# Memory values of the next layer computed at four layer boundaries of block 1, and a norm's factors one weight tile later

## The edit

Block 1 of the new kernel makes the memory values of a later layer at four more boundaries: after the cross attention and after the ffn, for both layers. At l = 0 these are the two halves of the values of block 1, l = 1; at l = 1 those of block 2, l = 0. The source of each half (the memory times the gain, as high and low parts) is made beside the output product ahead of the boundary ("mem_parts"), in tensors of its own or in the upper half of the idle source buffer. The second latent attention then has half of the memory keys as background (17 steps of background become 9), the other half of the keys goes to the mixer's boundary of that layer, and the dilated attention of block 2 has no values left (20 steps become 14). The latents and the squares of the heads move from the values' tensor to others, so that the values can be written early. Apart from that, a product with a norm, more than four tiles and no head norms runs its roots after tile 3 and its rows within tile 4, where it had them after tile 2 and within tile 3; its first outputs leave then. The rest of the diff threads the new arguments through.

```diff
@@ -173,9 +173,11 @@
-    def product(self, p, banks=None, cut=None, norm=None):
+    def product(self, p, banks=None, cut=None, norm=None, late=False):
+        waiting = []
         for n, tile in enumerate(p.tiles):
             tile["i"] = len(self.tiles)
             self.tiles.append(tile)
@@ -187,24 +189,27 @@
                 for m in part if tile["c"] == 0 else ():
                     self.held[self.take(("out", p.key, m), p.bank_freed(m), banks)] = True
                 self.step("product", tile, part)
+                if norm and (n == 4 and part[0] == tile["m0"] if late else tile["last"] and part[0] == 0):
+                    self.rows(norm)
                 if tile["last"]:
-                    if norm and part[0] == 0:
-                        self.rows(norm)
-                    self.step("leave", tile, part)
-                for m in part if tile["last"] else ():
-                    self.held[self.bank[("out", p.key, m)]] = False
+                    waiting.append((tile, part))
+                while waiting and not (late and n == 3):
+                    self.step("leave", *waiting[0])
+                    for m in waiting.pop(0)[1]:
+                        self.held[self.bank[("out", p.key, m)]] = False
                 yield n, part
     def run_product(self, p, norm=None, beside=None, banks=None, cut=None, after=None):
-        n = 0
+        late = bool(norm) and not after and len(p.tiles) > 4
+        at = 4 if late else 3
         if norm:
-            first = p.tiles[3]
-            cut = {3: [(0, 1), (1, first["g"] - 1)]}
-        for n, part in self.product(p, banks, cut, norm):
-            if norm and n == 2:
+            first = p.tiles[at]
+            cut = {at: [(0, 1), (1, first["g"] - 1)]}
+        for n, part in self.product(p, banks, cut, norm, late):
+            if norm and n == at - 1:
                 self.roots(norm)
-            if norm and n == 3 and part[0] == 0:
+            if norm and n == at and part[0] == first["m0"]:
                 continue
             if after:
                 after(n, part)
@@ -257,7 +262,7 @@
             if c < KD:
                 self.step("apply", r, c, x, x_new)
             if c:
-                self.step("chunk", n, c - 1, after)
+                self.step("chunk", n, c - 1, after if c <= 4 else self.last_tile())
             if c == 2:
                 self.fill_all()
@@ -307,23 +312,23 @@
-    def mem_part(self, key, which, gain, c, dest):
+    def mem_part(self, key, which, gain, c, dest, after=None):
         g = len(self.mem_turn)
         self.mem_turn.append((key, c))
         self.mem_chunks[(key, c)] = g
-        self.step("mem_part", key, which, gain, c, dest)
-    def mem_parts(self, key, which, gain, dest):
+        self.step("mem_part", key, which, gain, c, dest, after)
+    def mem_parts(self, key, which, gain, dest, after=None):
         self.step("mem_begin", key, which)
         yield
         for c in range(KD):
-            self.mem_part(key, which, gain, c, dest)
+            self.mem_part(key, which, gain, c, dest, after)
             if c % 2:
                 yield
-    def mem_keys(self, key, which, l, data, banks):
+    def mem_keys(self, key, which, l, data, banks, first=0, count=KD):
         w = ("w_xkv", "xa_w_kv_2")[which]
-        p = Product((key, "keys"), w, l, KD, chunk_columns(0, KD), key, data, "mem_k", MEM, group=2, made=which)
+        p = Product((key, "keys"), w, l, KD, chunk_columns(P * first, count), key, data, "mem_k", MEM, group=2, made=which, half=first)
         for _ in self.product(p, banks):
             yield
         if which == 1:
...
@@ -340,9 +345,9 @@
         for _ in self.product(p, banks):
             yield
-    def mem_job(self, key, which, l, gain, dest, halves, banks=(6, 7)):
+    def mem_job(self, key, which, l, gain, dest, halves, banks=(6, 7), keys=KD):
         yield from self.mem_parts(key, which, gain, dest)
-        yield from self.mem_keys(key, which, l, dest, banks)
+        yield from self.mem_keys(key, which, l, dest, banks, 0, keys)
         for half in range(halves):
             yield from self.mem_values(key, which, l, half, dest, banks)
@@ -473,8 +478,8 @@
     s.fill_all()
     s.phase()
-    steps = 17
-    s.background.append(s.mem_job(("mem", 0, l, 0), 0, l, ("g_x_mem", KD * l), "halves", 1))
+    steps = 9 if l else 17
+    s.background.append(s.mem_job(("mem", 0, l, 0), 0, l, ("g_x_mem", KD * l), "halves", 1 - l, keys=KD // 2 if l else KD))
     units = [dict(t=t, h=h, col=4 * t + h, turn=t, first=h == 0, finish=h == 3, width=S)
              for t in range(TB) for h in range(MLA_HEADS)]
     mla = Attend(("mla_a", l), "mla", units, 2, ("turn_copy", ("heads", l, 2 * TB - 1)), l)
@@ -488,7 +493,7 @@
     s.run(post, KD, S, "rstd_tok", "rstd", ["dve"] * KD)
     out = Product(("w_out", l), "w_out", l, KD, chunk_columns(0, KD), turn, "in", "wide", gain=("g_mix_post", KD * l), post=post)
     s.run_product(out, None, s.mem_parts(key, 0, ("g_x_mem", KD * l), "mem"))
-    s.background.append(s.mem_values(key, 0, l, 1, "mem", (6, 7)))
+    s.background.append(s.mem_keys(key, 0, l, "mem", (6, 7), KD // 2, KD // 2) if l else s.mem_values(key, 0, l, 1, "mem", (6, 7)))
     s.fill(2)
     new, n = ("x", 1, l, "mix"), ("pre", 1, l, "x")
     s.post_norm(post, n, ("g_x_pre", KD * l), x, new, s.last_tile())
@@ -504,6 +509,12 @@
         if tile == 7:
             for c in {4: (4,), 5: (5,), 7: (6, 7)}.get(part[0], ()):
                 s.step("chunk", n, c, i - 1 if c < 6 else i)
+def next_memory(l, half):
+    which, layer = (1, 0) if l else (0, 1)
+    return ("mem", which, layer, "ahead", half), which, layer, (("mem_norm_g_2", 0) if l else ("g_x_mem", KD))
 def cross(s, which, l, norm, x, next_gain, post_gain=None):
@@ -532,7 +543,10 @@
         post = ("post", 1, l, "cross")
         s.run(post, KD, S, "rstd_tok", "rstd", ["dve"] * KD)
         out = Product(("xo", which, l), w_o, l, KD, chunk_columns(0, KD), turn, "in", "wide", gain=(post_gain, KD * l), post=post)
-        s.run_product(out)
+        key, which, layer, gain = next_memory(l, 0)
+        s.run_product(out, None, s.mem_parts(key, which, gain, "cross"))
+        s.background.append(s.mem_values(key, which, layer, 0, "cross", (6, 7)))
+        s.fill(2)
         s.post_norm(post, n, (next_gain, KD * l), x, new, s.last_tile())
     else:
         s.pre_norm(n, (next_gain, KD * l), new)
@@ -553,10 +567,15 @@
         p = Product(("ffn_out", l, half), "w_ffn_out", l, n, chunk_columns(0, KD), made, "h", "ffn_out" if half else "ffn_first",
                     k0=a0, gain=("g_ffn_post", KD * l), post=post)
         beside = iter(())
-        if l == 0 and half == 0:
+        if half:
+            key, which, layer, gain = next_memory(l, 1)
+            beside = s.mem_parts(key, which, gain, "upper", s.last_tile())
+        elif l == 0:
             s.step("mem_whole", 1)
             beside = mem_factors(s, 1)
         s.run_product(p, None, beside)
+    s.background.append(s.mem_values(key, which, layer, 1, "upper", (6, 7)))
+    s.fill(2)
     new = ("x", 1, l, "ffn")
     s.post_norm(post, next_n, next_gain, x, new, s.last_tile())
     return next_n, new
...
@@ -682,14 +701,14 @@
         pass
     s.phase()
-    s.background.append(s.mem_job(("mem", 1, l), 1, l, ("mem_norm_g_2", 0), "halves", 2))
+    s.background.append(s.mem_job(("mem", 1, l), 1, l, ("mem_norm_g_2", 0), "halves", 0))
     units = []
     for h2 in range(8):
         for t in ((3, 0), (2, 1))[h2 // 4]:
             h = h2 % 4
             units.append(dict(t=t, h=h, col=4 * t + h, turn=t, first=h == 0, finish=h == 3, width=(t + 1) * P))
     a = Attend(("dil_a", l), "dil", units, 3, ("left_v", (v.key, TB - 1)), l)
-    s.attend(a, 20)
+    s.attend(a, 14)
     s.fill_all()
     turn = ("dil_o", l)
     s.turn_tokens(turn, range(4), ("left_v", (a.key, "finish", len(units) - 1)))
@@ -862,11 +881,12 @@
         self.gains = sb(ctx, "gains", [P, dram["gains"].shape[1]])
         self.constants = sb(ctx, "constants", [P, dram["constants"].shape[1]])
         self.o_tok = in_rows(self.wide, TB)
-        self.lat = self.v_mem[:, :, :].rearrange("p a b -> p (a b)")[:, 0:TB * LATENT].rearrange("p (t f) -> p t f", t=TB)
         self.head_tok = self.kT[:, :, :].rearrange("p a b -> p (a b)")[:, 0:2 * 384].rearrange("p (s f) -> p s f", s=2)
-        self.gate, self.up = in_rows(self.kT, 4)[:, 0:2, :], in_rows(self.v_mem, 4)[:, 0:2, :]
+        self.gate = in_rows(self.kT, 4)[:, 0:2, :]
         self.relu = self.gate
         self.mem_now = sb(ctx, "mem_now", [P, KD, MEM])
+        self.latents = [a[:, :, :].rearrange("p a b -> p (a b)")[:, 0:TB * LATENT].rearrange("p (t f) -> p t f", t=TB)
+                        for a in (self.v_mem, self.mem_now)]
         self.exps, self.turned = {}, {}
         def attention(space, kind, depth, width):
@@ -928,11 +948,14 @@
                 self.x_inv = sb(space, "inv", [P, TB * X_HEADS])
```

(29 more changed lines are left out.)

## What the kernel has to compute

```python
def first_block(...):                      # block 1
    for l in range(DEPTH):                 # DEPTH = 2
        h = rmsnorm(x, g_mix_pre[l])
        ...                                # diff, sliding-window and latent attention of h
        mix = jnp.concatenate([o_a, o_b, o_c], axis=-1) @ w_out[l]
        x = x + rmsnorm(mix, g_mix_post[l])

        xo = cross_attention(rmsnorm(x, g_x_pre[l]), rmsnorm(mem, g_x_mem[l]), w_xq[l], w_xkv[l], w_xo[l])
        x = x + rmsnorm(xo, g_x_post[l])

        gate, up = jnp.split(rmsnorm(x, g_ffn_pre[l]) @ w_ffn_in[l], 2, axis=-1)
        f = (jax.nn.silu(gate) * up) @ w_ffn_out[l]
        x = x + rmsnorm(f, g_ffn_post[l])
    return x

def cross_attention(h, mem_n, w_q, w_kv, w_o):   # memory_xattn of block 2 has head norms on q and k too
    q = (h @ w_q).reshape(B, S, X_HEADS, X_HEAD_DIM)
    k, v = jnp.split(mem_n @ w_kv, 2, axis=-1)   # memory keys and memory values
    ...
    return o @ w_o

def second_block(...):                     # block 2
    mem_n = rms_norm(mem, mem_norm_g)
    for l in range(DEPTH):
        h = rms_norm(x, mix_norm_g[l])
        ...                                # l = 0: dilated attention and recurrence; l = 1: pooling
        x = x + memory_xattn(rms_norm(x, xattn_norm_g[l]), mem_n, xa_w_q[l], xa_w_kv[l],
                             xa_q_norm_g[l], xa_k_norm_g[l], xa_w_o[l])
        x = x + sq_relu_mlp(rms_norm(x, mlp_norm_g[l]), mlp_w1[l], mlp_w2[l])
    return x
```

## Where the time went without the edit

| | before |
|---|---|
| median time of 3 executions | 3203.1 us (3198.95 to 3206.49) |
| profiled execution, its own time | 3211.55 us |
| its span | 3210.2 us |
| TensorE busy (PE) | 3006.0 us, 94% |
| VectorE busy (DVE) | 1649.8 us, 51% |
| ScalarE busy (ACT) | 1251.3 us, 39% |
| GpSimd busy (POOL) | 119.3 us, 4% |
| mean granted TensorE clock | 0.953 of full speed |
| HBM read | 257.59 MB, 81 GB/s |

### One profiled run, no edit

How to read it: one execution, slowest core, us unless ns; L and a number is a source line. 1 busy time by engine, 2 the same in 40 slices (tenths; PEclk the granted TensorE clock), 3 DMA queues, 4 the chain that set the end, 5 groups by cost and what they waited for, 6 DMA issues and landing times.

```text
span 3210.2 us, 35391 instructions
## 1 busy us (share of the span) xinstructions
PE 3006.0 (94%) x14000; PEld 2448.9 (76%) x14000; DVE 1649.8 (51%) x2795; ACT 1251.3 (39%) x2072; POOL 119.3 (4%) x102
## 2 busy tenths in 40 slices
PE   7989998999989899989999898999999987999999
PEld 6767776888876777768888676778888865788887
DVE  6654555434456555554344676555434456554342
ACT  4564434333335554343233453434423333343141
POOL 1000100000010000000000100000000012000000
PEclk8989998999988999999999898999999988999999
DMA  4112312233220123113223132321232332123222
GB/s 136 34 30 84 97 53 77 90 109 98 92 73 27 47 76 105 53 57 101 99 93 98 59 105 73 99 79 53 90 101 96 95 98 90 35 85 101 97 94 84
DMA packets 78356, 261.98 MB, mean 82 GB/s; under 512 B 8944, under 2 KB 15472, under 8 KB 77552
## 3 DMA queue, kind: packets, MB, share of 16 engines
q1 hardware_dynamic: 77472, 258.25, 25.0%
q10 hardware_dynamic: 720, 1.48, 0.1%
HBM read 257.59 MB, written 2.10 MB: 81 GB/s over the span
## 4 chain that ended last, share of the span: by engine, by line
PE 80%; DVE 12%; ACT 4%; issue 2%; DMA 1%; POOL 0%; DVEq 0%; ACTq 0%; SPq 0%
PE bank L1041 21%; PE bank L1044 21%; PE bank L1042 21%; PE bank L1156 4%; PE bank L1172 4%; DVE w_lo L1513 2%; PE bank L1163 2%; DVE xT L1555 2%; PE bank L1036 2%; PE bank L1038 2%; PE bank L1079 2%; PE bank L1037 2%; PE bank L1065 1%; DVE in_lo L1544 1%; DVE wide L1552 1%
## 5 line engine op out<-in xcount | busy, mean ns | idle before, releaser
L1513 DVE TENSOR_TENSOR w_lo<-stage,w_hi 128x1024 fp32r<-128x1024 f32 (+3 forms) x480 | 580.4, 1216 | 967.2 <-ACT w_hi L1199 965.7
L1041 PE MATMUL bank<-in_hi,w_hi 128*128 128x512 f32 (+1 forms) x2400 | 944.5, 394 | 24.4 <-DVE w_lo L1513 10.9
L1044 PE MATMUL bank<-in_lo,w_hi 128*128 128x512 f32 (+1 forms) x2400 | 931.0, 388 | 21.9 <-DVE in_lo L1544 14.0
L1042 PE MATMUL bank<-in_hi,w_lo 128*128 128x512 f32 (+1 forms) x2400 | 928.7, 387 | 0.0
L1199 ACT ACTIVATE w_hi<-stage 128x1024 fp32r<-128x1024 f32 (+3 forms) x480 | 492.7, 1034 | 978.8 <-PE bank L1044 914.6
L1041 PEld LDWEIGHTS bank<-in_hi,w_hi 128*128 128x128 f32 x2400 | 463.1, 193 | 122.2 <-issue 21.2
L1044 PEld LDWEIGHTS bank<-in_lo,w_hi 128*128 128x128 f32 x2400 | 460.8, 192 | 121.6 <-DVE in_lo L1544 24.5
L1042 PEld LDWEIGHTS bank<-in_hi,w_lo 128*128 128x128 f32 x2400 | 462.0, 193 | 92.5 <-issue 5.0
L1041 PE MATMUL bank<-h_hi,w_hi 128*128 128x512 f32 x864 | 336.4, 389 | 0.0
L1044 PE MATMUL bank<-h_lo,w_hi 128*128 128x512 f32 x864 | 336.1, 389 | 0.0
L1042 PE MATMUL bank<-h_hi,w_lo 128*128 128x512 f32 x864 | 336.1, 389 | 0.0
(11 more groups left out here) (261 smaller groups left out, 3115.3 us busy)
## 6 DMA issues: line engine op xcount, KB each, us to landing
stage<-weights_dram SPq DMA_DIRECT2D x446, 512.0 KB, 3.5
mem_stage<-memT_dram SPq DMA_DIRECT2D x48, 128.0 KB, 2.5
stage<-weights_dram SPq DMA_DIRECT2D x16, 256.0 KB, 2.5
stage<-weights_dram SPq DMA_DIRECT2D x10, 384.0 KB, 3.0
stage<-weights_dram SPq DMA_DIRECT2D x8, 416.0 KB, 3.1
xT<-xT_dram SPq DMA_DIRECT2D x4, 512.0 KB, 7.6
mem_now<-memT_dram SPq DMA_DIRECT2D x2, 1024.0 KB, 6.3
outT_dram<-xT SPq DMA_DIRECT2D x2, 1024.0 KB, 5.1
```

The lines of the kernel that those rows point to most:

```text
L1041: pe.engine.matmul(out, hi[:, j, cols], src_hi[:, p.src0 + c, 0:p.width], start=first, stop=False)
L1042: pe.engine.matmul(out, lo[:, j, cols], src_hi[:, p.src0 + c, 0:p.width], start=False, stop=False)
L1044: mm = pe.engine.matmul(out, hi[:, j, cols], src_lo[:, p.src0 + c, 0:p.width], start=False, stop=last)
L1513: dve.engine.tensor_tensor(t.w_lo[:, r, 0:n], t.stage[:, s, 0:n], t.w_hi[:, r, 0:n].bitcast(F32), ALU.subtract).then_inc(dve.up(sig.w_lo, ...
```

## Timing with the edit

The edit saved 0.87% of the run time.

| | before | after |
|---|---|---|
| median time | 3202.6 us (3198.95 to 3206.49, 4 runs) | 3174.9 us (3171.61 to 3177.73, 4 runs) |
| profiled execution, its own time | 3211.55 us | 3171.61 us |
| mean granted TensorE clock in it | 0.953 | 0.966 |

The ratio is 0.9913, with a 95% interval of 0.9896 to 0.9930: faster by 27.7 us.

A forecast was written before the change was run, and what follows sets the result against it. The prediction took TensorE, 94% busy, to bound the kernel, idle where a post-norm hands over to the next layer. Its terms, -27 - 14 + 6 + 2 = -33 us, gave 3170 us, range 3148 to 3195.

The forecast's parts named there:

- What the attentions give back: Second latent attention and dilated attention: each loses about 22 us of filler and opens gaps, 3 us each given back.
- the latency of the softmax: Strongest way to slower: it binds the emptied attentions, most of 44 us stays idle, about 3215 us; slower 0.07.
- What a half costs at a boundary: At four boundaries: half of the memory values costs about 4.2 us instead of 10.9, saving 6.7.
- a common term: The 32 added memory parts and two dearer ffn-to-next boundaries: another 2 us given back.
- The net of the move: Values moved from the two attentions to four boundaries: about -27 us, with 6 and 2 us given back.
- The late order: Seven products, factors one tile later: less TensorE waiting for squares before the roots, 2 us each, -14 us.

## Review

### Why the prediction was right, and which terms were not

The change was forecast to save 33 us of 3203 and saved 27.7 us (3202.6 to 3174.9; ratio 0.9913, 0.9896 to 0.9930). That the time came so near is in part luck: two terms were off by 10 us and more, in opposite directions. The main cause is the moved memory values: with them alone the kernel took 3182.6 us, 21.2 us less than before. The second is the late order (the norm's factors one weight tile later): alone it gave 3188.1 us, 15.8 us less. By the times alone this ranking isn't clear of the noise (14.7 to 23.7 us against 12.2 to 19.9), but the profiles have it too: behind the first output transposes, where the work starts to differ, they are 25.3 and 14.6 us shorter. The direction and both mechanisms held; two terms within the first were off and cancelled.

- **What the attentions give back.** The prediction counted 3 us for each of the two attentions that lose their filler, 6 in all, and feared that the latency of the softmax would keep most of the 43.6 us as idle time. Neither happened. With the work left out of the attentions, and done nowhere, the kernel took 3153.5 us, 50.4 us less than before and 6.8 us more than the matmuls are worth. TensorE's idle time in the two stages fell by 4.3 us, from 30.1 to 25.9. The rest is within what the granted clock explains: by an estimate, 21.8 us of matmuls in each stage take 47.4 us in all at the stages' clocks of 0.95 and 0.89. This term missed by about 13 us, in the change's favour. The failed step is the idle time counted as about to open. The windows of before already hinted at it, with VectorE and ScalarE about half busy in both attentions (50.2 and 50.3 of 96 us, 72.7 and 55.9 of 123); but a chain of waits can bind a stage in which every engine is half busy, so only the run without the filler shows that TensorE bound them.
- **What a half costs at a boundary.** The prediction read 4.2 us from the difference between a hand-over that already held a half (mixer to cross, 42.5 us) and one that did not (cross to ffn, 38.4 us), and used it for four boundaries, with 2 us more in a common term. Measured, the four halves cost 29.2 us (3182.6 us for the moved values alone, against 3153.5 us for the kernel before without that work; the former also has the added memory parts, and keys for values at one boundary), 7.3 us each. Left out of the changed kernel they were worth 30 to 35 us (3139.9 us without them, 3169.7 and 3174.9 with them). The failed step is that two of the four boundaries are of another kind, which the prediction knew to be dearer but held for 2 us at most. Cross to ffn a half costs 5.1 us (38.2 to 43.3 us in layer 0), near the forecast. Behind the ffn it costs 9.5 us in layer 0 (37.7 to 47.2) and 8.2 in layer 1 (42.6 to 50.8). There two of its four weight tiles stood in front of the post-norm's roots and put them 5.6 us later, while TensorE still waited 2.7 us for the last squares. With the roots ahead of all values these two hand-overs got 3.1 and 2.1 us shorter (42.7 and 49.3 us; 36.3 and 44.4 with no values there), so that a half costs 6.4 and 4.9 us, as at the other two (5.5 to 6.5), which did not change. This term missed by about 10 us, against the change.
- **The net of the move.** -50.4 + 29.2 = -21.2 us, where the prediction had -27 + 6 + 2 = -19. It was right for a sum of two wrong terms.
- **The late order.** 2 us for each of seven products were forecast, 14 us. Alone it gave 15.8 us: 16.1 us at five products (1.1 to 4.5 each; at the first ffn_in the wait for the squares of 3.23 us became 0.66, and the roots ran at the full clock, 1.02 instead of 1.84 us), and a loss of 1.1 us at each of the two mlp_in products, which had no such wait. The list of the waits gave 14 places in total; which of the seven products were among them could have been read in the timeline. The chain of VectorE took back little at four of the products and most at the fifth, rg, where 6.24 us of wait went and 1.1 us was gained, since waits of 3.27 and 1.89 us for other work came in its place. Another 4.0 us were lost in the latent attention of layer 1 to a lower clock (see the last section).
- **The sum.** The two parts alone give 21.2 + 15.8 = 37.0 us, together they gave 27.7, or 33.9 in a second measurement (3203.6 to 3169.7). Both parts fill idle time around the same roots. At the five products the late order gave 16.1 us alone and 13.5 and 13.1 on top of the moved values, so about 3 us of the gains overlap; the prediction simply added the two. The other 6 us that the first measurement lacks stay open.

### What to carry to other kernels

A piece of background work should be priced twice, by a run that leaves it out of its old place and one that leaves it out of its new place: here 43.6 us of matmuls cost 50.4 us in one and 29.2 in the other, and the difference is the gain. A stage is best held against two profiles of the same kernel before a few us in it are called a gain or noise. Filler is not free just because TensorE idles somewhere in the stretch: look at which step starts the critical chain, and whether the filler, or what it calls for on the other engines, stands ahead of it.

### What the runs showed of the hardware

Behind the spread of the factors a hand-over goes by VectorE's chain, 3.18 us for most chunks, and about a third of that (1.1 us) is not its own work. In the changed kernel, VectorE at the cross-to-ffn hand-over:

```profile
535.20 1.81 DVE L1584 TENSOR_TENSOR xT<-xT,wide 128x512 f32<-128x512 f32 x1
...
544.78 0.69 DVE L1584 TENSOR_TENSOR xT<-xT,wide 128x512 f32<-128x512 f32 x1
```

and GpSimd at the same time:

```profile
535.17 1.29 POOL L2153 TENSOR_TENSOR sq_sum<-sq_sum,squares 128x512 f32<-128x512 f32 x1 [2.96 <-ACT squares L1245]
```

The same add to x takes 0.69 us alone and 1.81 us where GpSimd's sum of squares, which starts 0.03 us before it, is running: it ends 0.55 us after GpSimd's does. Four of the eight adds of this hand-over are long ones (1.79 to 1.81 us), five in the kernel before. The Trainium skill, in "SBUF — State Buffer", section "SBUF: two separate sides", says that GpSimd and a VectorE instruction with two SBUF inputs share a port pair, and whichever starts first holds it for its whole instruction, if the GpSimd operation reads SBUF. The trace agrees with that: the add ends 0.55 us behind GpSimd's sum, a little less than its 0.69 us alone. What the hand-over would take with the squares summed elsewhere wasn't tried.

The granted clock can fall at a place that goes with the kernel, and not with the execution. In the latent attention of layer 1 the same four matmuls, in the kernel before and then in the one with the late order alone, on TensorE:

```profile
1121.48 0.70 PE L1156 MATMUL bank<-qk 64*128 64x256 f32 x4
```

```profile
1105.70 1.23 PE L1161 MATMUL bank<-qk 64*128 64x256 f32 x4
```

The clock drops to its lower level there, for 6.8 us, in all five profiles of kernels with the late order (the changed kernel's two among them) and in none of the three without it. TensorE did the same work before it, busy 18.0 of 20 us in both. The attention took 150.0 us instead of 146.1 with the full filler, and 122.7 to 123.4 instead of 120.5 and 120.6 with half of the keys only. So part of what the late order gains is lost here, 4.0 us alone and 2.8 in the changed kernel. Why the clock falls there no run shows.

Other lengths do vary between executions of one kernel. Two profiles of the changed kernel took 317.7 and 321.6 us up to the first output transposes, and 69.8 and 68.9 us for the dilated attention, at a granted clock of 0.88 and 0.91.
